# A bf16 copy of the convolution's output, made in three pieces by two engines

## The chip, the cores and the metric

One Trainium2 chip, eight cores, each running the same program on one batch element; the cores do not talk to each other. The time of a run is the device time of the slowest core in microseconds. Each core has five engines with a queue of instructions of its own: TensorE (PE, matrix products), VectorE (DVE), ScalarE (ACT, functions by table), GpSimd (POOL) and SyncE (SP, which here starts DMA transfers). They meet only at semaphores: an instruction can wait until a counter has reached a value, and can raise one when it is done.

## What is computed

A layer with two groups of heads over 2048 latent tokens of width 1024, preceded by 256 context tokens. The part that this change is about, cut from the reference:

```
zx = project(x, sh_x, sc_x, norm_g, w_in)          # RMSNorm, modulation, one wide projection
xa, ga, u, v, gb = split_proj(zx)
xc = short_conv(xa, conv_w, conv_b)                 # 4 taps along the tokens
# per direction (forward, backward) and per head of 128 channels:
r = sigmoid(xc @ wa + ba);  i = sigmoid(xc @ wx + bx)
a = exp(-8 r softplus(-lam))
u_ = sqrt(1 - a*a) * (i * xc)
h = scan(a, u_)                                     # h_t = a_t h_(t-1) + u_t
y_lru = (h_forward + h_backward) * silu(ga)
y_sgu = gelu(u) * mixed(layernorm(gelu(v))) * silu(gb)
out = rmsnorm(x + g_x * (concat(y_lru, y_sgu) @ w_out), final_g)
```

The context's tokens run through the same scans ahead of the latent ones, which is why a row of the scan has 256 + 3 + 2048 = 2307 columns.

## The kernel before

The program of a core has three parts. A **prologue** loads and converts weights, normalises and transposes the tokens, projects `v` and computes the convolution of head 0. Then a **loop over eight heads** h = 0..7 of 128 channels each, written out in the same order for each head. Then an **output part**: 16 groups of 128 tokens, each multiplied with the output weights on TensorE (L891), scaled and normalised by VectorE and ScalarE and stored.

Everything is ordered by hand: each engine runs its own list (`pe_program`, `act_program`, `dve_program`, `pool_program`, `sync_program`), and there is no scheduler. PSUM is four pairs of banks of 1024 columns; a table (`fill`, `former`) says which product goes to which pair and whose reading must be over first.

In a head, the **names and lines** are these.

- `xa` (L835) is the projection that feeds the convolution, three pieces of 770 columns. The taps: ScalarE does the first (`act_tap`, L365, PSUM to `xc`), VectorE adds the other three (`dve_conv`, L549), so nine instructions for three pieces.
- The **bf16 copy** of `xc`, `xcb`, is what TensorE multiplies with the gate weights. VectorE makes it in one instruction of 2307 columns (`dve_cast`, L556).
- The **gates** (`pe_gate`, L876): 12 products j = 0..11 of 1024, 1024 and 259 columns, twelve because of two gates, two directions and three pieces. They go to two pairs of PSUM in turn, and ScalarE reads each with a tanh (`act_gate`, L411). Between them TensorE computes `gb` in four halves of eight products (L846). The pair into which the first half of `gb` is written was that of `ga`, piece 0, so this half waits until ScalarE has read that (`act_ga`, L396).
- ScalarE then makes `a` (`act_a`, L421), its square (`act_a2`, L429), the two gelus of `u` (`act_u`, L390, in a buffer `sp` that VectorE's `dve_gg`, L600, must have read before the second is written), and the roots (`act_root`, L436).
- VectorE in a head: the two products with the roots (`dve_u`, L568), the scans (L575 to L582), sum and product for `y` (L588, L595), the products with `xc` for this head's gates (`dve_w`, L562), then for the second group of heads `dve_gg`, `dve_mix`, `dve_fin` twice (L600, L605, L612), then the nine instructions of the next head's convolution and the copy.

So head h+1's convolution and copy stand at the end of VectorE's list for head h, and the roots of head h stand on ScalarE between and behind the taps of head h+1. The first product of the gates of each head carries the wait for the copy. At the end of the heads, TensorE's output part waits for ScalarE's gelu of `u` (`act_u` of head 7), and its second part for six loads of stored results of the earlier heads (L256), which SP issues when TensorE has finished `u` of head 7.

Of the kernel before, what the change touches and what calls it, by code (L numbers as in the profile page):

```python
# [9 lines left out]
AF = mybir.ActivationFunctionType  # L10
# [15 lines left out]
NV = 2307  # L26
# [8 lines left out]
def build_nc():  # L35
# [36 lines left out]
    with contextlib.ExitStack() as es:  # L72
# [3 lines left out]
        def sem(name):  # L76
            return es.enter_context(nc.semaphore(name))
# [15 lines left out]
        with contextlib.ExitStack() as s1:  # L93
# [12 lines left out]
        xc = sb(es, "xc", NQ, F32)  # L106
        xcb = sb(es, "xcb", NQ, BF16)
# [38 lines left out]
            "g_idz", "g_ident", "g_ones", "g_negh", "g_pad", "g_rstd", "g_vrs", "g_ors")]  # L146
        a_cs, a_e1, a_sp, a_ssq, a_xm, a_gv, a_tap, a_gb, a_u, a_ga, a_gate, a_a, a_a2, a_sq, a_osq = [sem(n) for n in (
            "a_cs", "a_e1", "a_sp", "a_ssq", "a_xm", "a_gv", "a_tap", "a_gb", "a_u", "a_ga", "a_gate", "a_a", "a_a2", "a_sq", "a_osq")]
        v_cst, v_csb, v_mod, v_gm, v_ms, v_xs, v_xm, v_gx, v_bt, v_bst, v_mv, v_ve, v_vh = [sem(n) for n in (
# [210 lines left out]
        def act_tap(e, h, i):  # L360
            f0 = fpair("xa", h, i)
            e.wait_ge(p_xa, 3 * h + i + 1)
            if h >= 1 and i == 0:
# [3 lines left out]
                         scale=par[:, P_CW + h * 4 + 1:P_CW + h * 4 + 2], bias=par[:, P_CB + h:P_CB + h + 1]).then_inc(a_tap)  # L367

        def act_v(e, n):
            e.wait_ge(p_v, n + 1)  # L370
            if n >= 4:
                e.wait_ge(v_vh, n - 3)
            e.activation(out=gv[:, (n % 4) * D:(n % 4 + 1) * D], in_=pslice(fpair("v", n, 0), 1024), func=AF.Gelu_apprx_tanh).then_inc(a_gv)
# [86 lines left out]
        def act_program(e):  # L460
# [14 lines left out]
            for g in range(1, 9):  # L475
                if g >= 2:
                    act_v(e, 2 * g - 3)
                if g == 5:
                    e.wait_ge(d_conv, 32)
                    act_tap(e, 0, 0)  # L480
                if g == 7:
                    act_tap(e, 0, 1)
# [18 lines left out]
            for h in range(8):  # L501
# [17 lines left out]
                if h < 7:  # L519
# [6 lines left out]
                    act_root(e, h, 0)  # L526
                    act_tap(e, h + 1, 2)
                    act_root(e, h, 1)
                else:
                    act_root(e, h, 0)  # L530
# [21 lines left out]
        def dve_cast(e, h):  # L552
            e.wait_ge(v_cv, 9 * h + 9)
            if h >= 1:
                e.wait_ge(p_gate, 12 * h)
            e.tensor_copy(out=xcb[:, 0:NV], in_=xc[:, 0:NV]).then_inc(v_xcb)  # L556

# [308 lines left out]
        def pe_gate(e, h, j):  # L866
            gate, d, q = 1 - j // 6, j // 3 % 2, j % 3
            c0, c1 = GPIECES[q]
            if j == 0:
                e.wait_ge(v_xcb, h + 1)  # L870
                e.wait_ge(d_wg[h % 2], 16 * (h // 2 + 1))
            c = pe_free(e, "g", h, j)
# [184 lines left out]
```

## Time and profile before

| | |
|---|---|
| runs of the kernel | 611.22 us median of 3 (610.36 to 611.6) |
| the profiled execution, its own time | 611.58 us |
| its spans, first to last instruction, cores 0 to 7 | 610.0, 607.3, 608.2, 608.5, 608.9, 609.1, 608.0, 608.5 us |
| busy on core 0, the slowest | PE 494.0 us (81%), DVE 483.3 (79%), ACT 387.6 (64%), POOL 70.3 (12%) |
| chain that ended last, by engine | PE 39%, DVE 22%, issue 20%, ACT 10%, DMA 7% |
| eight copies L556 | 10.9 us of VectorE, 1364 ns each |
| TensorE's wait for them | 30.9 us in 7 waits |

The shares are means over three parts with different limits. In the slices of the page VectorE is at 9 tenths or more all through the loop over the heads (from about 190 to 490 us), and TensorE is at 9 tenths or more in the output part behind it. All rows below are of core 0 where nothing else is said; times in them count from the start of the span.

### The profile page before, as it was taken

Reading aid. Unit: us, or ns where it says so; the run is one execution under the profiler, and the core shown is the slowest. Engines: PE = TensorE matmul, PEld = TensorE weight load, DVE = VectorE, ACT = ScalarE, POOL = GpSimd, SP = SyncE. Lnnn points to the kernel's source line nnn. Section 1 sums busy time; section 2 is a strip of 40 time slices with the busy share of each in tenths; the row PEclk is TensorE's granted clock in tenths of the full one; section 3 lists DMA queues with packets and bytes.
Section 4 is the critical chain, followed back from the end, with each engine's and each line's share of the span. In section 5 each row is a group of like instructions: output and inputs, shape, how many; then the busy total and the mean of one; then the engine's idle time right before and its main releaser. Section 6 shows DMA issues by size and latency. Waiting matters only on the chain.

```text
span 610.0 us, 7573 instructions; the slowest of 8 cores (607.3 to 610.0 us)
## 1 busy us (share of the span) xinstructions
PE 494.0 (81%) x2498; PEld 237.7 (39%) x2498; DVE 483.3 (79%) x461; ACT 387.6 (64%) x385; POOL 70.3 (12%) x105
## 2 busy tenths in 40 slices
PE   0137879999897896896897897888878699999993
PEld 0133546554353352352342343343433344444441
DVE  2342897986359999999999999999999898775554
ACT  2125674633988988987987997897897960222111
POOL 0002333212101111110110100110000000110001
PEclk9996897999998998998998998998998999999997
DMA  7999998002413226931338831421400475564422
GB/s 185 340 333 308 231 225 142 1 1 53 44 18 35 26 54 75 149 43 19 61 36 86 130 35 17 69 27 18 69 1 1 136 228 189 196 229 164 167 107 103
DMA packets 55254, 66.37 MB, mean 109 GB/s; under 512 B 40304, under 2 KB 40304, under 8 KB 55152
## 3 DMA queue, kind: packets, MB, share of 16 engines
q1 hardware_dynamic: 15408, 49.89, 24.2%
q0 software_dynamic: 39808, 15.99, 24.0%
q8 instruction: 21, 0.34, 0.2%
q14 instruction: 17, 0.14, 0.1%
HBM read 69.81 MB, written 14.16 MB: 138 GB/s over the span
## 4 chain that ended last, share of the span: by engine, by line
PE 39%; DVE 22%; issue 20%; ACT 10%; DMA 7%; SPq 1%; DVEq 0%; ACTq 0%; POOLq 0%; POOL 0%
PE ps L891 18%; PE ps L825 8%; PE ps L846 6%; DVE ti L582 4%; DVE ti L562 4%; DMA adaW<-w_in 4%; DVE xc L549 4%; DMA adaW<-ada_w 3%; DVE ti L568 3%; PE ps L904 2%; ACT a L421 2%; DVE ti L588 2%; PE ps L835 2%; ACT tr L429 2%; ACT L436 1%
## 5 line engine op out<-in xcount | busy, mean ns | idle before, releaser
L846 PE MATMUL ps<-xmT,wr 128*128 128x512 bf16 x768 | 183.8, 394 | 6.9 <-ACT tr L411 6.7
L846 PEld LDWEIGHTS ps<-xmT,wr 128*128 128x128 bf16 x768 | 76.5, 100 | 105.6 <-issue 25.0
L876 PE MATMUL ps<-xcb,wg 128*128 128x512 bf16 (+1 forms) x160 | 45.6, 385 | 43.0 <-DVE xcb L556 30.9
L549 DVE SCALAR_TENSOR_TENSOR xc<-ps,par,xc 128x770 f32<-128x770 f32 x72 | 72.7, 1018 | 8.0 <-ACT xc L365 2.4
L835 PE MATMUL ps<-xmT,wr 128*128 128x388 bf16 x384 | 65.8, 327 | 5.5 <-ACT sp L390 4.9
L825 PE MATMUL ps<-W,xmT 128*128 128x512 bf16 x256 | 61.7, 400 | 8.4 <-DVE W L650 5.4
L891 PE MATMUL ps<-W,V 128*128 128x512 bf16 x256 | 61.2, 386 | 4.3 <-ACT sp L390 4.2
L277 POOL DMA_DIRECT2D wr<-w_in x32 | 28.8, 900 | 253.0 <-PE ps L846 199.1
L411 ACT ACTIVATE ti<-ps,der 128x1024 f32<-128x1024 f32 (+1 forms) x48 | 41.4, 901 | 19.6 <-PE ps L876 19.6
L835 PEld LDWEIGHTS ps<-xmT,wr 128*128 128x128 bf16 x384 | 36.5, 97 | 33.0 <-issue 8.6
L891 PE MATMUL ps<-ti,xmT 128*128 128x512 bf16 x192 | 46.7, 379 | 0.0
L562 DVE SCALAR_TENSOR_TENSOR ti<-ti,xc 128x2307 f32<-128x2307 f32 x16 | 40.3, 2556 | 7.6 <-ACT ti L411 7.6
L411 ACT ACTIVATE tr<-ps,der 128x1024 f32<-128x1024 f32 (+1 forms) x48 | 39.8, 906 | 4.1 <-PE ps L876 4.1
L876 PEld LDWEIGHTS ps<-xcb,wg 128*128 128x128 bf16 x160 | 13.9, 100 | 72.0 <-issue 65.5
L825 PEld LDWEIGHTS ps<-W,xmT 128*128 128x128 bf16 x256 | 25.8, 102 | 40.5 <-issue 14.6
L568 DVE TENSOR_TENSOR ti<-ti,tr 128x2307 f32<-128x2307 f32 x16 | 40.3, 2555 | 1.4 <-ACT tr L436 1.4
L539 ACT ACTIVATE gub<-tr 128x1024 f32<-128x1024 f32 x8 | 8.5, 1056 | 49.3 <-DVE tr L793 49.3
L891 PEld LDWEIGHTS ps<-W,V 128*128 128x128 bf16 x256 | 25.2, 99 | 36.0 <-issue 7.1
L429 ACT ACTIVATE tr<-tr,der 128x2307 f32<-128x2307 f32 x16 | 36.9, 2305 | 0.8
L421 ACT ACTIVATE a<-tr,der 128x2307 f32<-128x2307 f32 x16 | 37.0, 2311 | 0.2
L582 DVE TENSOR_TENSOR_SCAN ti<-a,ti 128x2048 f32<-128x2048 f32 x8 | 35.9, 4485 | 0.8
L577 DVE TENSOR_TENSOR_SCAN ti<-a,ti 128x2048 f32<-128x2048 f32 x8 | 35.9, 4484 | 0.8
(89 smaller groups left out, 666.9 us busy)
## 6 DMA issues: line engine op xcount, KB each, us to landing
xin<-x SPq DMA_DIRECT2D x16, 512.0 KB, 11.6
wr<-w_in POOLq DMA_DIRECT2D x32, 256.0 KB, 4.5
out<-tr SPq DMA_DIRECT2D x16, 512.0 KB, 2.9
adaW<-ada_w SPq DMA_DIRECT2D x4, 1024.0 KB, 11.9
V<-ada_w SPq DMA_DIRECT2D x4, 1024.0 KB, 21.2
adaW<-w_in SPq DMA_DIRECT2D x4, 1024.0 KB, 21.1
gub<-x SPq DMA_DIRECT2D x8, 512.0 KB, 4.2
a<-x SPq DMA_DIRECT2D x8, 512.0 KB, 4.1
```

Of the source, the lines that this page charges most:

```text
L411: e.activation(out=dst[:, c0:c1], in_=pslice(fpair("g", h, j), c1 - c0), func=AF.Tanh, scale=0.5, bias=der[:, hbo + col:hbo + col + 1]).th ...
L421: e.activation(out=a[:, 0:NV], in_=tr[:, 0:NV], func=AF.Exp, scale=der[:, Q_CH + col:Q_CH + col + 1], bias=der[:, Q_CH + col:Q_CH + col + ...
L429: e.activation(out=tr[:, 0:NV], in_=tr[:, 0:NV], func=AF.Exp, scale=der[:, Q_CL + col:Q_CL + col + 1], bias=der[:, Q_CL + col:Q_CL + col + ...
L549: e.scalar_tensor_tensor(out=xcp, in0=src[:, :, tp:tp + 385], scalar=par[:, P_CW + h * 4 + tp:P_CW + h * 4 + tp + 1], in1=xcp, op0=ALU.mul ...
L562: e.scalar_tensor_tensor(out=ti[:, 0:NV], in0=ti[:, 0:NV], scalar=1.0, in1=xc[:, 0:NV], op0=ALU.add, op1=ALU.mult).then_inc(v_w)
L568: e.tensor_tensor(out=ti[:, 0:NV], in0=ti[:, 0:NV], in1=trs[s % 2][:, 0:NV], op=ALU.mult).then_inc(v_u)
L582: e.tensor_tensor_scan(out=ti[:, XO:NV][:, ::-1], data0=a[:, XO:NV][:, ::-1], data1=ti[:, XO:NV][:, ::-1], initial=ti[:, 0:1], op0=ALU.mul ...
L825: i = e.matmul(pslice(c + hf * 512, 512), lhsT=xmT[:, k * XP + o:k * XP + o + 128], rhs=W16[:, k * 1024 + hf * 512:k * 1024 + (hf + 1) * 5 ...
L835: m = e.matmul(pslice(c + b * 512, 388), lhsT=wr[:, k * 128:(k + 1) * 128], rhs=xmT[:, k * XP + o:k * XP + o + 388], start=(k == 0), stop= ...
L846: m = e.matmul(pslice(c + b * 512, 512), lhsT=wr[:, slot * 1024 + k * 128:slot * 1024 + (k + 1) * 128], rhs=xmT[:, k * XP + o:k * XP + o + ...
L876: m = e.matmul(pslice(c + q0 - c0, q1 - q0), lhsT=wg2[:, wo:wo + 128], rhs=xcb[:, q0:q1], start=True, stop=True)
L891: m = e.matmul(pslice(opair(tg) + hf * 512, 512), lhsT=lt, rhs=wo[:, o:o + 512], start=(first and kc == kcs[0]), stop=(last and kc == kcs[ ...
```

## The change

The copy `xcb` is made in three pieces of 770, 770 and 767 columns. The first two are made by ScalarE, the last by VectorE. For head 0 the two stand in ScalarE's prologue (at g = 6 and g = 8); for head h+1 the first stands between the third tap and the second root, and the second behind the second root. VectorE's instruction keeps its place and its waits and shrinks from 2307 to 767 columns. TensorE's first gate product j = 0 waits for ScalarE's two pieces, the second, j = 1, for VectorE's.

```diff
+        def act_cast(e, h, i):
+            e.wait_ge(v_cv, 9 * h + 3 * i + 3)
+            if h >= 1:
+                e.wait_ge(p_gate, 12 * h)
+            e.activation(out=xcb[:, 770 * i:770 * i + 770], in_=xc[:, 770 * i:770 * i + 770], func=AF.Copy).then_inc(a_xcb)
...
                 if g == 5:
                     e.wait_ge(d_conv, 32)
                     act_tap(e, 0, 0)
+                if g in (6, 8):
+                    act_cast(e, 0, g // 2 - 3)
                 if g == 7:
                     act_tap(e, 0, 1)
...
                     act_root(e, h, 0)
                     act_tap(e, h + 1, 2)
+                    act_cast(e, h + 1, 0)
                     act_root(e, h, 1)
+                    act_cast(e, h + 1, 1)
...
-            e.tensor_copy(out=xcb[:, 0:NV], in_=xc[:, 0:NV]).then_inc(v_xcb)
+            e.tensor_copy(out=xcb[:, 1540:NV], in_=xc[:, 1540:NV]).then_inc(v_xcb)
...
             if j == 0:
+                e.wait_ge(a_xcb, 2 * h + 2)
+            if j == 1:
                 e.wait_ge(v_xcb, h + 1)
+            if j == 0:
                 e.wait_ge(d_wg[h % 2], 16 * (h // 2 + 1))
```

ScalarE's list at the end of head 0, before: the taps of head 1 are L365, the square of `a` L429, the roots L436, the silu of `ga` of head 1 L396, the first two tanhs L411.

```order
L365 ACTIVATE xc<-ps,par 128x770
L429 ACTIVATE tr<-tr,der 128x2307
L365 ACTIVATE xc<-ps,par 128x770
L436 ACTIVATE tr<-tr 128x2307
L365 ACTIVATE xc<-ps,par 128x770
L436 ACTIVATE tr<-tr 128x2307
L396 ACTIVATE ystg<-ps 128x1024
L411 ACTIVATE ti<-ps,der 128x1024 x2
```

The same place now. The lines have moved by a few: L435 is the square, L442 the roots, L402 the silu, L417 the tanhs; L373 is the new copy.

```order
L365 ACTIVATE xc<-ps,par 128x770
L435 ACTIVATE tr<-tr,der 128x2307
L365 ACTIVATE xc<-ps,par 128x770
L442 ACTIVATE tr<-tr 128x2307
L365 ACTIVATE xc<-ps,par 128x770
L373 ACTIVATE xcb<-xc 128x770
L442 ACTIVATE tr<-tr 128x2307
L373 ACTIVATE xcb<-xc 128x770
L402 ACTIVATE ystg<-ps 128x1024
L417 ACTIVATE ti<-ps,der 128x1024 x2
```

The second root has one copy ahead of it, the silu and the tanhs have two.

TensorE's list where head 1 begins, before, with the semaphores that each row waits on: L876 are the gates, L846 behind them the first half of `gb`.

```order
L876 MATMUL ps<-xcb,wg 128x512 [waits v_xcb,d_wg1,v_cv]
L876 MATMUL ps<-xcb,wg 128x512
L876 MATMUL ps<-xcb,wg 128x512 [waits v_cv]
L876 MATMUL ps<-xcb,wg 128x512
L846 MATMUL ps<-xmT,wr 128x512 [waits a_ga,d_rgb]
```

And now (L889 are the gates, L856 is `gb`).

```order
L889 MATMUL ps<-xcb,wg 128x512 [waits a_xcb,d_wg1,v_cv]
L889 MATMUL ps<-xcb,wg 128x512
L889 MATMUL ps<-xcb,wg 128x512 [waits v_xcb,v_cv]
L889 MATMUL ps<-xcb,wg 128x512
L856 MATMUL ps<-xmT,wr 128x512 [waits a_ga,d_rgb]
```

Nothing has changed its place; the wait for VectorE's piece has gone from the first gate to the second, and the first waits for ScalarE. The half of `gb` waits for the silu of `ga` (a_ga) as it did.

## Rows read from the trace of the kernel before

**Rows 1.** One period: us, busy us of PE, PEld, DVE, ACT, POOL, clock, DMA share, GB/s.

```profile
324.57:368.75 44.18, 36.39 (x180) 16.78 (x180) 42.10 (x27) 38.33 (x33) 4.31 (x5) 0.96 0.72 89
```

**Rows 2.** Timeline of VectorE, end of a head: start us, length us, instruction, [idle before].

```profile
314.31 9.79 DVE L549 SCALAR_TENSOR_TENSOR xc<-ps,par,xc 128x770 f32<-128x770 f32 x9
...
324.27 1.37 DVE L556 CAST xcb<-xc 128x2307 bf16<-128x2307 f32 x1 [0.17 <-DVE xc L549]
...
345.72 5.03 DVE L562 SCALAR_TENSOR_TENSOR ti<-ti,xc 128x2307 f32<-128x2307 f32 x2
350.66 1.22 DVE L600 TENSOR_TENSOR gub<-gub,sp 128x1024 f32<-128x1024 f32 x1
```

**Rows 3.** Timeline of VectorE: last part of the convolution for head 7, and its copy.

```profile
453.36 3.27 DVE L549 SCALAR_TENSOR_TENSOR xc<-ps,par,xc 128x770 f32<-128x770 f32 x3 [0.44 <-ACT xc L365]
456.80 1.36 DVE L556 CAST xcb<-xc 128x2307 bf16<-128x2307 f32 x1 [0.17 <-DVE xc L549]
```

**Rows 4.** Timeline of ScalarE, the stretch of rows 2.

```profile
319.75 0.98 ACT L365 ACTIVATE xc<-ps,par 128x770 f32<-128x770 f32 x1
...
322.76 1.28 ACT L396 ACT_TABLE_LOAD   x1
324.06 1.02 ACT L396 ACTIVATE ystg<-ps 128x1024 bf16<-128x1024 f32 x1
326.77 2.12 ACT L411 ACTIVATE ti<-ps,der 128x1024 f32<-128x1024 f32 x2 [1.69 <-PE ps L876]
...
330.65 1.60 ACT L411 ACTIVATE ti<-ps,der 128x259 f32<-128x259 f32 x2 [0.84 <-PE ps L876]
...
349.05 1.02 ACT L390 ACTIVATE sp<-ps 128x1024 f32<-128x1024 f32 x1
351.97 1.02 ACT L390 ACTIVATE sp<-ps 128x1024 f32<-128x1024 f32 x1 [1.90 <-DVE gub L600]
```

**Rows 5.** Timeline of TensorE where a head begins.

```profile
326.00 1.48 PE L876 MATMUL ps<-xcb,wg 128*128 128x512 bf16 x4 [4.29 <-DVE xcb L556]
327.27 3.17 PE L846 MATMUL ps<-xmT,wr 128*128 128x512 bf16 x8
```

**Rows 6.** Timeline of VectorE, copies: head 1 on core 0; heads 1 and 7 on core 5.

```profile
191.75 1.36 DVE L556 CAST xcb<-xc 128x2307 bf16<-128x2307 f32 x1 [0.17 <-DVE xc L549]
...
188.95 1.36 DVE L556 CAST xcb<-xc 128x2307 bf16<-128x2307 f32 x1 [0.17 <-DVE xc L549]
...
455.90 1.36 DVE L556 CAST xcb<-xc 128x2307 bf16<-128x2307 f32 x1 [0.17 <-DVE xc L549]
```

**Rows 7.** Groups of instructions: xcount, busy us, mean ns of one, idle before.

```profile
L646 DVE CAST xmT<-adaW 128x2048 bf16<-128x2048 f32 x4 | 4.9, 1227 | 11.7 <-DMA adaW<-ada_w 11.7
...
L447 ACT ACTIVATE W<-adaW 128x2048 bf16<-128x2048 f32 x2 | 3.8, 1914 | 4.6 <-DMA adaW<-w_in 4.6
```

**Rows 8.** Stretches behind that wait, as rows 1; the granted clock is third from the end.

```profile
328.00:330.00 2.00, 2.00 (x6) 0.70 (x5) 2.00 (x2) 1.81 (x2) 0.00 (x0) 0.54 1.99 218
330.00:332.00 2.00, 2.00 (x12) 0.97 (x10) 1.90 (x3) 1.34 (x2) 0.00 (x0) 1.00 0.00 0
```

**Rows 9.** Timelines of ScalarE in the prologue and of VectorE in head 0.

```profile
120.16 1.02 ACT L373 ACTIVATE adaW<-ps 128x1024 f32<-128x1024 f32 x1 [2.43 <-PE ps L825]
...
173.95 1.23 DVE L600 TENSOR_TENSOR gub<-gub,sp 128x1024 f32<-128x1024 f32 x1 [12.30 <-ACT sp L390]
```

**Rows 10.** Timeline of TensorE, head 7 and the start of the output part.

```profile
460.18 3.27 PE L846 MATMUL ps<-xmT,wr 128*128 128x512 bf16 x8
...
487.00 12.12 PE L891 MATMUL ps<-W,V 128*128 128x512 bf16 x48 [4.16 <-ACT sp L390]
```

**Rows 11.** Line L256, the last two of its six loads, and their times to landing.

```profile
L256 SPq DMA_DIRECT2D xmT<-yspill x2: 543/582/620, 484.2 to 484.9; - x2
...
DMA to landing us min/median/max: 12.8/13.4/14.0
```

**Rows 12.** Timeline of TensorE, a wait in the prologue.

```profile
51.48 4.42 PE L825 MATMUL ps<-W,xmT 128*128 128x512 bf16 x10 [3.04 <-ACT W L447]
```

More of the change, by code:

```diff
@@ L146, in build_nc @@
             "g_idz", "g_ident", "g_ones", "g_negh", "g_pad", "g_rstd", "g_vrs", "g_ors")]
-        a_cs, a_e1, a_sp, a_ssq, a_xm, a_gv, a_tap, a_gb, a_u, a_ga, a_gate, a_a, a_a2, a_sq, a_osq = [sem(n) for n in (
-            "a_cs", "a_e1", "a_sp", "a_ssq", "a_xm", "a_gv", "a_tap", "a_gb", "a_u", "a_ga", "a_gate", "a_a", "a_a2", "a_sq", "a_osq")]
+        a_cs, a_e1, a_sp, a_ssq, a_xm, a_gv, a_xcb, a_tap, a_gb, a_u, a_ga, a_gate, a_a, a_a2, a_sq, a_osq = [sem(n) for n in (
+            "a_cs", "a_e1", "a_sp", "a_ssq", "a_xm", "a_gv", "a_xcb", "a_tap", "a_gb", "a_u", "a_ga", "a_gate", "a_a", "a_a2", "a_sq", "a_osq")]
         v_cst, v_csb, v_mod, v_gm, v_ms, v_xs, v_xm, v_gx, v_bt, v_bst, v_mv, v_ve, v_vh = [sem(n) for n in (
```

## The prediction

> **What bounds the kernel now.** I read the page first, then the stretches by head, then the three timelines of one head side by side, and last the places where the loop begins and ends. The page says that VectorE is saturated from about 190 to 490 us and TensorE behind that, so the copy is to be judged in the first of these parts. The stretch of one head [rows 1] lasts 44.18 us; VectorE is busy for 42.10 of them, ScalarE for 38.33. What VectorE lacks is made of waits of 0.17 us between dependent instructions of its own, as the one ahead of the copy [rows 2], and of one small wait for another engine: where the convolution for head 7 ends, its last three instructions start 0.44 us late, released by ScalarE's third tap [rows 3]. So two rings have nearly the same length. The first is VectorE's own list. The second runs on VectorE from the last piece of the convolution over copy, products, scans and L562 to the gelu product L600 (350.66), then over ScalarE (second gelu at 351.97, which waited for L600, then a, tap, square, tap, root, third tap) and back into the convolution [rows 2, 4]. The copy is in both.
>
> A third ring could become the bound: ScalarE's list alone. Between the third tap and the first gelu of `u` (349.05 to 350.07) it waits for TensorE, 1.69 us ahead of the first tanh and 0.84 us ahead of the third [rows 4]. The gelu's reader L600 starts at 350.66, which is 0.59 us after it; a release between these engines takes about 0.17 us, as between VectorE's own, so the third ring has 0.42 us to spare. TensorE waits 4.29 us for the copy in each head [rows 5], but it has slack there and hurts only through the tanhs.
>
> The copies of heads 1 and 7 start at 191.75 and 456.80: six periods of 44.17 us [rows 3, 6]. On core 5 they start at 188.95 and 455.90, so 44.49 us each: there the third ring is at the limit already.
>
> **The change part by part.** I count from C, the end of the convolution, 314.31 + 9.79 = 324.10 [rows 2].
>
> VectorE's copy. Before, 2307 columns take 1.364 us [rows 6]; a copy of the same kind with 2048 columns takes 1.227 [rows 7]. That is 0.137 us for 259 columns, 0.53 ns each, so 767 columns take 1.364 - 1540 x 0.00053 = 0.55 us. Saved: 0.82 us a head. Bounds: at least 0.45 us, a third of the whole; at most 9.79 / 9 = 1.09 us, what a two-input instruction of 770 columns takes [rows 2], if the short copy lost its speed. I take 0.55, by the two rows of the same kind; the bounds make the saving 0.27 to 0.91.
>
> ScalarE's two copies. The nearest rows: a copy of 2048 columns takes 1.914 us [rows 7], which by length alone would be 0.72 for 770 columns; a tap of 770 columns takes 0.98 [rows 4] and has a scale and a bias to fetch. I take 0.86, the middle, and 1.7 us for both. The Trainium skill (ScalarE: Activation LUTs, section What ACT_TABLE_LOAD costs) gives 186 ns and 0.833 ns per element for an ACTIVATE with immediate operands, and 93 ns of overlap with the next; by the page two copies would delay what is behind them by an estimated 1.5 us instead of 1.7, and the third ring would have 0.2 us more. The tap's row bears out that such a length is near 0.9 us; the page's split has no row here.
>
> What the copies delay. The third tap is ahead of them, so the second ring is untouched but for VectorE's shorter copy. The second root ends at C - 1.34 now (the table load behind it starts at 322.76) and at C - 0.5 then; its reader is the second product L568, behind VectorE's copy and a first product, at about C + 3. So it costs nothing. Behind it, the silu of `ga` ended at C + 0.98 and will end at C + 2.7. The first tanh started at C + 2.67 because it waited for the gates [rows 4], so it does not move; the 1.69 us are filled.
>
> TensorE. The first gate started at C + 1.90 [rows 5]. Now it needs ScalarE's second piece, done at C - 0.5 + 0.86 = C + 0.35; with the 0.36 us that the release took before (copy's end 325.64 to 326.00) it starts at C + 0.7, 1.2 us sooner. VectorE's piece ends at C + 0.17 + 0.55, in time for the second gate. But the first half of `gb` has to wait for the silu of `ga`, so it cannot start before C + 2.8; it started at C + 3.17 [rows 5]. TensorE's lead shrinks from 1.2 to 0.4 us, unless the clock returns sooner. In the stretch behind the wait the granted clock is 0.54, the lower level for nearly all of it, then 1.00 [rows 8]: eight products take 3.17 us there. As the first product now comes 1.2 us sooner, up to 0.8 us of this can come back. So the third tanh and all that follows on ScalarE come 0.4 to 1.2 us sooner against C.
>
> The third ring then: 0.42 to spare, less 0.82 because VectorE comes sooner to L600, plus 0.4 to 1.2: 0.0 to 0.8 us. It just holds, and VectorE's list stays the bound: 43.35 us a head.
>
> Head 0. ScalarE's copies in the prologue fall among waits for TensorE of 2.43 us [rows 9], of which there are several; cover gone, they would cost 1.7 us once. VectorE's shorter copy gains nothing there: VectorE waits 12.30 us later in head 0 for ScalarE's gelu [rows 9], which hangs on TensorE's products. Cost and gain zero.
>
> The end. The convolution for head 7 ends at 453.36 + 3.27 = 456.63. From the gates of head 7 to the output part the chain is TensorE and ScalarE: the output part waits 4.16 us for the gelu of head 7 [rows 10]. So here counts not the 0.82 but the lead of the third ring: `gb` starts at C + 3.55 now [rows 10] and at C + 2.8 then, 0.75 us, at most 1.2; I take 0.9. Behind it TensorE works 12.12 us to 499.12 and then needs the six loads, of which the last is issued at 484.9 and lands after 14.0 us, at 498.9 [rows 11]: 0.2 us before it is needed. These are issued when TensorE has done `u`, which moves by the same 0.9, so they neither help nor hurt; but a larger gain than this is soon cut off.
>
> **Sum**, against the profiled execution with its span of 610.0 and its time of 611.58 (1.58 around it): six periods from the copy of head 1 to the convolution for head 7, 6 x 0.82 = 4.9, and 0.9 at the end: 5.8 us. 611.58 - 5.8 = 605.8. The profiled execution was 0.36 over the median of the runs, so 605.4 us.
>
> **The rivals.**
>
> *ScalarE becomes the bound.* Each copy costs as much as the tap, 0.98, and the clock returns no sooner. Then `gb` starts at C + 3.05, the lead is 0.1, the third ring lacks 0.3 us, and a head gains 0.5: 3.1 for six, 0.5 at the end, 611.22 - 3.6 = 607.6. For it: core 5 is at that limit now. Against it: both at their bounds.
>
> *The clock stays up.* TensorE's wait shrinks from 4.3 to about 3.1 us; if the clock no longer fell, `gb` would be done before ScalarE asks, and the end would gain up to 2.5 instead of 0.9, cut to some 2 by the loads. The heads gain nothing more on core 0. 604.2. Against it: behind a wait of 3.04 us ten products took 4.42 [rows 12], 0.44 each, twice what they take in L891's 48 for 12.12. The Trainium skill (TensorE: Matmul & The Clock Gate, section What's actually happening) says that an array without work is put back to half rate and that work releases it; by that rule a shorter wait has the better chance to keep the clock, and the time would be the 604.2 us worked out here.
>
> *VectorE's short copy is slow.* At 1.09 us the saving is 0.27 a head: 1.6, and 0.9 at the end: 608.7.
>
> *Nothing to measure.* Something shown only weakly in the trace (the third tap later by a half microsecond through the new semaphore traffic, the loads at the end) eats the gain: 610.5 to 611.5.
>
> *Slower.* The copy function evicts the root's table. Then three more table loads of 1.28 us [rows 4] stand around the two copies and the second root. All of it reaches the silu of `ga` and so `gb`; the third ring grows by 3.85 over its 43.35: 3.03 us a head over now, 18 for six, 3 at the end, 632 us. It decides from 0.8 us of extra delay on, where a head is back at 44.17. Against it: the taps between the roots bring no load, and the copies L447 in the prologue stand between squares without one.
>
> **How the numbers follow.** Chances: the forecast 0.60, ScalarE the bound 0.15, clock up 0.10, slow short copy 0.05, nothing 0.06, slower 0.04. The forecast's own range is 604.6 to 606.6. The first three cases hold 0.85, so the range goes from 603.8 to 607.9, which takes in their ends. About 0.2%, 1.2 us, is what a measurement of this kernel can tell from no change. Faster by more: 0.60 + 0.15 + 0.10 + 0.05 = 0.90; within: 0.06; slower: 0.04.
>
> **What would show it.** VectorE's copy at 0.55 us, eight times; ScalarE's at 0.86, sixteen, with no table load beside them. Starts of VectorE's copies 43.35 us apart on core 0, with no wait of the gelu product for the gelu. The first tanh straight behind the silu. The first gate about 0.7 us after the convolution's end, then a second wait of TensorE, for the silu, ahead of `gb`. The output part 5.8 us sooner. A wait of the gelu product for the gelu of 0.3 us or more in most heads would prove the first rival, granted clocks near 1.00 behind the gates the second.

## The result, and the profile after

| | before | after |
|---|---|---|
| median of the runs | 611.45 us (11) | 609.35 us (11; 608.3 to 610.18) |
| ratio, with its 95% interval | | 0.9967 [0.9958, 0.9977] |
| the profiled execution | 611.58 us | 609.54 us |
| mean span of the eight cores | 608.56 us | 606.74 us |
| six periods, copy of head 1 to copy of head 7, mean of the cores | 266.11 us | 265.16 us |
| from the end of the convolution for head 7 to the end, mean of the cores | 153.23 us | 152.25 us |

The change makes the kernel 2.0 us faster (0.33%), where 5.8 us were forecast. The part ahead of the loop's periods is as long as before (189.22 and 189.33 us in the mean). The end gained 0.98 us, close to the 0.9 of the forecast. The six periods gained 0.95 us in place of 4.9: the loop's term of the sum failed. The end has the size that was forecast, but not from what was forecast; the section on the prediction shows it. In some executions the cores of one die show a lower clock and take some per cent longer; every ratio here leaves these out.

The page of after, its head, its busy times and the shares of the chain that ended last:

```profile
span 608.0 us, 7627 instructions; the slowest of 8 cores (602.9 to 608.0 us)
...
PE 503.5 (83%) x2498; PEld 237.6 (39%) x2498; DVE 477.3 (78%) x461; ACT 398.3 (66%) x401; POOL 69.8 (11%) x105
...
PE 52%; ACT 24%; issue 10%; DMA 7%; DVE 6%; SPq 1%; ACTq 0%; DVEq 0%; POOLq 0%; POOL 0%
```

VectorE has 6.0 us less to do than before, in the loop 0.8 us a head, as meant. But its share of the chain fell from 22% to 6%, and TensorE's and ScalarE's together rose from 49% to 76%. VectorE is no longer what the loop runs at.

The profiled core is core 5 now, and the rows below are its rows. The six stretches from the start of VectorE's copy in one head to that in the next, heads 1 to 7 (columns as in [rows 1]):

```profile
189.34:232.72 43.38, 36.22 (x180) 16.48 (x180) 41.30 (x27) 39.57 (x35) 5.14 (x6) 0.96 0.34 41
232.72:277.42 44.70, 39.08 (x180) 17.42 (x180) 41.40 (x27) 39.66 (x35) 4.25 (x5) 0.89 0.64 84
277.42:322.09 44.67, 39.08 (x180) 17.32 (x180) 41.39 (x26) 39.55 (x35) 4.80 (x6) 0.89 0.31 39
322.09:365.46 43.37, 36.21 (x180) 16.53 (x180) 41.30 (x26) 39.66 (x35) 4.30 (x5) 0.96 0.80 90
365.46:410.35 44.89, 39.20 (x180) 17.50 (x180) 41.39 (x26) 39.66 (x35) 4.26 (x5) 0.89 0.30 38
410.35:454.98 44.63, 39.10 (x180) 17.34 (x180) 41.39 (x27) 39.66 (x35) 1.75 (x2) 0.89 0.22 30
```

Read the first number of each row, then PE busy and the clock. Two of the six have the 43.37 us that were forecast, with clock 0.96. Four have 44.6 to 44.9, with the same work on every engine, but TensorE takes 2.9 us longer over its 180 products and its mean clock is 0.89. Core 0 shows the same two kinds: 44.10, 43.37, 44.87, 44.48, 43.38, 44.92. Core 7, whose span is 602.9 us, has only one that is over 44.1.

So the comparison to make is a short head beside a long one. With C for the end of the convolution, as in the prediction, C is 321.92 in the head that lasts 43.37 us. TensorE and ScalarE there:

```profile
322.43 1.67 PE L889 MATMUL ps<-xcb,wg 128*128 128x512 bf16 x4 [2.49 <-ACT xcb L373]
...
324.26 2.11 ACT L417 ACTIVATE ti<-ps,der 128x1024 f32<-128x1024 f32 x2
...
324.61 2.59 PE L856 MATMUL ps<-xmT,wr 128*128 128x512 bf16 x8 [0.52 <-ACT ystg L402]
...
327.04 0.71 PE L889 MATMUL ps<-xcb,wg 128*128 128x259 bf16 x3
...
327.41 1.60 ACT L417 ACTIVATE ti<-ps,der 128x259 f32<-128x259 f32 x2
...
329.63 1.02 ACT L388 ACTIVATE gub<-ps 128x1024 f32<-128x1024 f32 x1 [0.61 <-PE ps L856]
...
345.81 1.02 ACT L396 ACTIVATE sp<-ps 128x1024 f32<-128x1024 f32 x1
```

In the long head that follows the first short one, C is 232.55; the last two rows are the gelu and, on VectorE, the product that waits for it:

```profile
233.02 1.19 PE L889 MATMUL ps<-xcb,wg 128*128 128x512 bf16 x4 [3.16 <-ACT xcb L373]
...
235.24 3.57 PE L856 MATMUL ps<-xmT,wr 128*128 128x512 bf16 x8 [1.03 <-ACT ystg L402]
...
238.61 1.28 PE L889 MATMUL ps<-xcb,wg 128*128 128x259 bf16 x3
...
239.13 0.48 ACT L417 ACTIVATE ti<-ps,der 128x259 f32<-128x259 f32 x1 [1.22 <-PE ps L889]
...
240.04 1.11 ACT L417 ACTIVATE ti<-ps,der 128x1024 f32<-128x1024 f32 x1 [0.43 <-PE ps L889]
...
242.25 1.02 ACT L388 ACTIVATE gub<-ps 128x1024 f32<-128x1024 f32 x1 [1.10 <-PE ps L856]
...
258.43 1.02 ACT L396 ACTIVATE sp<-ps 128x1024 f32<-128x1024 f32 x1
...
259.62 1.23 DVE L610 TENSOR_TENSOR gub<-gub,sp 128x1024 f32<-128x1024 f32 x1 [1.23 <-ACT sp L396]
```

Both heads start alike against C: the gates at C + 0.5, `gb` (L856) at C + 2.7. Then the first half of `gb` and the gates behind it start 2.43 us apart in one (324.61 to 327.04) and 3.37 in the other (235.24 to 238.61), and the products behind go on slower. Up to L388 ScalarE waits once in the short head, for 0.61 us, and three times in the long one, for 2.75 us. The first gelu of `u` ends at C + 24.91 in one and at C + 26.90 in the other; VectorE asks for it at about C + 25.6. One is in time by 0.7 us, the other is late by 1.2 us.

What differs is the clock. The stretches of the long head, from the gates on:

```profile
233.00:235.00 2.00, 1.19 (x4) 0.24 (x4) 2.00 (x2) 1.99 (x3) 0.00 (x0) 0.73 1.34 128
235.00:240.00 5.00, 4.76 (x12) 1.77 (x13) 4.89 (x4) 3.39 (x4) 0.00 (x0) 0.50 1.00 115
240.00:242.00 2.00, 2.00 (x9) 0.85 (x8) 2.00 (x1) 1.11 (x1) 0.00 (x0) 0.82 1.06 154
```

and of the short one:

```profile
323.00:324.00 1.00, 1.00 (x3) 0.15 (x1) 1.00 (x1) 0.99 (x2) 0.00 (x0) 0.50 2.42 239
...
326.00:327.00 1.00, 1.00 (x6) 0.39 (x4) 1.00 (x1) 1.00 (x2) 0.00 (x0) 0.96 0.00 0
```

0.50 is 1.2 GHz, 1.00 is 2.4 GHz. In the short head the clock is back at 326.1, C + 4.2; in the long one at 240.7, C + 8.2. In the kernel before it was back at C + 5.7 in the head of [rows 8], which is one of core 0; on its cores 2 to 6 it was back at C + 6.6 to 7.3. The same reading for eight of the twelve heads of cores 0 and 7 (time of the return, then the head's length) shows that the length follows the return:

| the clock is back at 1.00 at | C + 3.8 | C + 4.2 | C + 5.3 | C + 6.3 | C + 7.0 | C + 7.7 | C + 8.2 | C + 8.6 |
|---|---|---|---|---|---|---|---|---|
| length of the head, us | 43.37 | 43.38 | 43.44 | 43.70 | 44.10 | 44.48 | 44.87 | 44.92 |

Of the other four, two repeat a column and two are off it by 0.1 us: C + 4.5 gave 43.51, with 0.70 us for VectorE's copy itself, and C + 8.3 gave 44.76.

In all 56 heads (heads 1 to 7 of the eight cores) the clock fell, at some point between C and C + 3, and stayed low for 3.4 us (18 heads) or for 6.8 us (38). The forecast needed a return by about C + 5. Which of the two it was went with the place of the fall: a fall between C + 0.2 and C + 0.85 lasted 3.4 us in all 15 heads, one between C + 0.9 and C + 1.85 lasted 6.8 us in 34 of 35 (of the other six, the four at C + 0.1 lasted 6.8 us, those at C + 1.9 and C + 2.9 lasted 3.4). The kernel before has both lengths too: all 19 falls at C + 1.5 or later lasted 3.4 us, all 37 at C + 0.5 or earlier lasted 6.8.

### The profile page after: what moved, and what is told of

It reads as the page before. It is cut to its first block, busy times and chain, and to the rows that moved or that the text cites. A ratio compares the mean times of both kernels' runs of the same rounds, so it can differ in the third digit from the quotient of the medians.

```text
span 608.0 us, 7627 instructions; the slowest of 8 cores (602.9 to 608.0 us)
## 1 busy us (share of the span) xinstructions
PE 503.5 (83%) x2498; PEld 237.6 (39%) x2498; DVE 477.3 (78%) x461; ACT 398.3 (66%) x401; POOL 69.8 (11%) x105
## 3 DMA queue, kind: packets, MB, share of 16 engines
q1 hardware_dynamic: 15408, 49.89, 24.9%
## 4 chain that ended last, share of the span: by engine, by line
PE 52%; ACT 24%; issue 10%; DMA 7%; DVE 6%; SPq 1%; ACTq 0%; DVEq 0%; POOLq 0%; POOL 0%
PE ps L904 18%; PE ps L856 15%; PE ps L835 6%; PE ps L845 6%; DMA adaW<-w_in 4%; ACT tr L442 4%; ACT tr L417 4%; PE ps L889 3%; ACT tr L435 3%; ACT a L427 3%; DMA adaW<-ada_w 2%; ACT xc L365 2%; PE ps L917 2%; ACT L427 1%; ACT xcb L373 1%
## 5 line engine op out<-in xcount | busy, mean ns | idle before, releaser
L856 PE MATMUL ps<-xmT,wr 128*128 128x512 bf16 x768 | 195.0, 411 | 12.1 <-ACT tr L417 6.7
L856 PEld LDWEIGHTS ps<-xmT,wr 128*128 128x128 bf16 x768 | 78.4, 103 | 121.2 <-issue 47.6
L889 PE MATMUL ps<-xcb,wg 128*128 128x512 bf16 (+1 forms) x160 | 47.5, 395 | 30.3 <-ACT xcb L373 18.3
L845 PEld LDWEIGHTS ps<-xmT,wr 128*128 128x128 bf16 x384 | 36.9, 97 | 28.5 <-issue 3.5
L417 ACT ACTIVATE ti<-ps,der 128x1024 f32<-128x1024 f32 (+1 forms) x48 | 41.3, 901 | 10.0 <-PE ps L889 9.8
L417 ACT ACTIVATE tr<-ps,der 128x1024 f32<-128x1024 f32 (+1 forms) x48 | 39.7, 906 | 4.4 <-PE ps L889 4.4
L889 PEld LDWEIGHTS ps<-xcb,wg 128*128 128x128 bf16 x160 | 14.0, 102 | 60.8 <-issue 55.5
L435 ACT ACTIVATE tr<-tr,der 128x2307 f32<-128x2307 f32 x16 | 36.9, 2306 | 0.8
```

The costliest lines, as they stand in the source:

```text
L417: e.activation(out=dst[:, c0:c1], in_=pslice(fpair("g", h, j), c1 - c0), func=AF.Tanh, scale=0.5, bias=der[:, hbo + col:hbo + col + 1]).th ...
L435: e.activation(out=tr[:, 0:NV], in_=tr[:, 0:NV], func=AF.Exp, scale=der[:, Q_CL + col:Q_CL + col + 1], bias=der[:, Q_CL + col:Q_CL + col + ...
L845: m = e.matmul(pslice(c + b * 512, 388), lhsT=wr[:, k * 128:(k + 1) * 128], rhs=xmT[:, k * XP + o:k * XP + o + 388], start=(k == 0), stop= ...
L856: m = e.matmul(pslice(c + b * 512, 512), lhsT=wr[:, slot * 1024 + k * 128:slot * 1024 + (k + 1) * 128], rhs=xmT[:, k * XP + o:k * XP + o + ...
L889: m = e.matmul(pslice(c + q0 - c0, q1 - q0), lhsT=wg2[:, wo:wo + 128], rhs=xcb[:, q0:q1], start=True, stop=True)
```

## The experiments

Three groups, each sent with the kernel before on its own chip, so the ratios compare and the medians less so. Two kernels of the second group gave no ratio and were timed again in the third.

**First group: take the low clock away, or ScalarE's copies.** `fill12` puts twelve further products into TensorE's list ahead of the wait for ScalarE's pieces. They repeat a half of `ga` that is computed right behind them and overwrites them.

```diff
             pe_half(e, "ga", h, i, 0, 3, d_rga)
+            if h >= 1 and i == 1:
+                for r in range(12):
+                    e.matmul(pslice(c + 512, 512), lhsT=wr[...], rhs=xmT[...], start=True, stop=True)
             pe_half(e, "ga", h, i, 1, 3, d_rga).then_inc(p_ga)
```

> The changed kernel, with twelve more products of 512 columns on TensorE just ahead of the second half of ga, piece 1, of heads 1 to 7 (they write where that half then writes, so the result is the same). They take 2.6 us of the 2.3 to 3.2 us in which TensorE waits for ScalarE's copy. Theory 1, the clock: in four of six periods the granted clock is at its lower level for some 7 us behind the gates of a new head, ScalarE's gelu of u comes 1.2 to 1.5 us late, and VectorE waits. With TensorE at work through the wait the clock stays up in most heads, all periods become 43.4 us and the time about 604 us (609.4 less four times 1.3). Theory 2, the copies alone: ScalarE's list is too long by the two copies whatever the clock; nothing changes, 609.4. Theory 3, the second wait of TensorE for the silu of ga pulls the clock down by itself: it falls as before, 608 to 609.4.

Measured: ratio 0.9899 [0.9886, 0.9912], 606.22 us beside 612.54 of before on that chip. All six periods of every core are 43.37 us, and their sum is 260.25 in the mean, 4.9 less than after. One of them on core 0, and the products where a head begins:

```profile
191.13:234.49 43.36, 37.55 (x192) 17.32 (x192) 41.29 (x26) 39.44 (x35) 4.26 (x5) 1.00 0.32 40
```

```profile
321.63 1.02 PE L896 MATMUL ps<-xcb,wg 128*128 128x512 bf16 x4 [0.34 <-issue]
...
323.76 1.89 PE L856 MATMUL ps<-xmT,wr 128*128 128x512 bf16 x8 [1.11 <-ACT ystg L402]
```

Twelve products more, and 1.5 us less of busy time than a long head of after. The second wait is still there (1.11 us), but with at most 0.6 us of a first wait ahead of it the clock stays at 1.00 and `gb`'s eight products take 1.89 us. With the clock held up the loop's sum is 5.9 us below that of before. The copy has 4.8 of them, next to the 4.9 of the forecast: that is the distance to `before_fill18` below, which has the long copy and the clock held up too. The other 1.1 are what the low clock cost the kernel before.

`fill12_hole` also fills the second wait, with four products: the two of the second gate, j = 1, twice over ahead of their turn:

```diff
+            for r in range(4 if h >= 1 and j == 1 else 0):
+                e.matmul(pslice(c + 512 * (r % 2), 512), lhsT=wg2[:, wo:wo + 128], rhs=xcb[...], start=True, stop=True)
             for q0 in range(c0, c1, 512):
```

> As fill12, and the two products of the second gate are done twice more ahead of their counted time (four products, 0.9 us), which fills the second wait of TensorE, for the silu of ga, of 0.4 to 1.1 us. Theory 1: as fill12, about 604 us, perhaps 0.5 less. Theory 3, the second wait counts: here, and only here, the clock stays up and the time is about 604. Theory 2: 609.4.

Measured: 0.9881 [0.9863, 0.9898], periods 43.37, their sum 260.26, the tail 152.70. Once the first wait is filled the second costs nothing that can be told apart.

`before_fill18` is the kernel before with eighteen such products in its longer wait.

> The kernel before, with eighteen such products (3.9 us) in its wait of 4.3 us for VectorE's copy. Theory 1: the cores whose periods are 44.4 to 44.75 us come down to 44.17; the slowest core had 44.17 already and gains only at the end, where the gates of head 7 run at the higher clock: 1 to 2 us, 609.5 to 610.5. Theory 2: no change, 611.4.

Measured: 0.9999 [0.9989, 1.0008], where a gain of 1 to 2 us was expected. The clock is 0.97 to 0.99, and every period on every core is now the 44.17 us of VectorE's list; in the kernel before cores 2 to 6 had 44.4 to 44.75.

```profile
189.76:233.94 44.18, 39.23 (x202) 18.23 (x201) 42.10 (x27) 38.11 (x33) 4.26 (x5) 1.00 0.32 39
```

The loop's sum falls by 1.06 us in the mean, to 265.05, but the mean span by 0.45 only, and the slowest core by nothing: at the end TensorE waits 1.0 to 3.9 us for the loads of xmT, and the tail is as long as before (153.35). So the clock alone, without the shorter copy, gives nothing to the kernel before; and the 0.42 us to spare that the prediction read from core 0 [rows 2, 4] were not there on the cores 2 to 6.

`short_only` is the kernel before with VectorE's copy cut to the last 767 columns in heads 1 to 7 and nothing of ScalarE's; two thirds of the copy are left out.

```diff
-            e.tensor_copy(out=xcb[:, 0:NV], in_=xc[:, 0:NV]).then_inc(v_xcb)
+            c0 = 1540 if h >= 1 else 0
+            e.tensor_copy(out=xcb[:, c0:NV], in_=xc[:, c0:NV]).then_inc(v_xcb)
```

> The kernel before with VectorE's copy cut to its last 767 columns for heads 1 to 7, and no copy by ScalarE: the first 1540 columns of the bf16 copy stay those of head 0, so the gates of heads 1 to 7 are computed from wrong data (what is left out: two thirds of the copy). It has VectorE's saving, a first gate about 0.8 us sooner than before, a silu of ga that is early, and so no second wait of TensorE. Theory 1 in the form that the second wait matters, and theory 2: periods of 43.4 us in all heads, 605 us. If the earlier start of the gates alone is enough to draw out the lower clock, periods of 44 to 44.7 again, 607 to 609.

Measured: 0.9919 [0.9906, 0.9931]. On each core one to three of the six periods are 44.1 to 44.2, the rest 43.37; the sum is 261.51.

```profile
190.07:233.44 43.37, 36.38 (x180) 16.81 (x180) 41.29 (x27) 38.27 (x33) 5.14 (x6) 0.96 0.33 41
...
276.81:320.97 44.16, 38.59 (x180) 17.48 (x180) 41.39 (x26) 38.33 (x33) 4.80 (x6) 0.88 0.32 39
```

The low clock reaches VectorE here too, without ScalarE's copies, but less often and with less (0.7 to 0.85 us in place of up to 1.5). Here `gb` starts between C + 1.95 and C + 2.76, straight behind the gates; in after always at C + 2.70, behind its wait. In 14 heads here the clock fell between C + 1.3 and C + 1.6, and it was back 3.4 us later in all of them; in after a fall between C + 0.9 and C + 1.85 lasted 6.8 us in 34 of 35. The clock is the cause; ScalarE's copies, by holding `gb` back, raise its price.

**Second group: the other rivals.** `copies_unused` is the kernel before with ScalarE's two copies added at their places, written where nobody reads them, and with the waits that keep that buffer safe.

```diff
+                    act_cast(e, h + 1, 0)
                     act_root(e, h, 1)
+                    act_cast(e, h + 1, 1)
```

> The kernel before, whole, with ScalarE's two copies of 770 columns added at the places of the change, but written to a buffer that nobody reads; TensorE waits for VectorE's full copy as before. So it has the cost on ScalarE without the gain on VectorE. Theory 2, the copies alone lengthen ScalarE's ring: VectorE waits for the gelu in most heads and the time is 3 to 5 us over before (ratio 1.005 to 1.008). Theory 1, they only fill the wait ahead of the first tanh, and what counts is when TensorE's gates start and what the clock then does: ratio 1.000 within 0.001, mean clock as before, near 0.947.

The first timing gave no ratio. The second:

> The kernel before with ScalarE's two copies added and not used, timed again, since the first time gave no usable ratio; its profile had the periods of the kernel before. Theory 1: ratio 0.999 to 1.001. Theory 2, the copies alone cost what was missing, 3 to 4 us: 1.005 to 1.007.

Measured: 0.9999 [0.9989, 1.0008]; the sum of the periods is 266.25, before 266.11. Three cores have 44.17, the others up to 44.9, as in the kernel before; one of the long ones on core 0, and TensorE at its end, where the next begins (that one lasts 44.63):

```profile
190.38:235.27 44.89, 37.35 (x180) 17.21 (x180) 42.19 (x27) 39.78 (x35) 5.13 (x6) 0.92 0.32 39
```

```profile
237.00 1.86 PE L887 MATMUL ps<-xcb,wg 128*128 128x512 bf16 x4 [4.47 <-DVE xcb L567]
238.65 3.62 PE L857 MATMUL ps<-xmT,wr 128*128 128x512 bf16 x8
```

1.7 us more of ScalarE's work a head cost nothing by themselves while VectorE makes the whole copy, which speaks against ScalarE's load as the cause.

`one_piece` gives ScalarE the first piece only; VectorE copies 1537 columns, and the first gate waits for both.

```diff
-                    act_cast(e, h + 1, 1)
...
-            e.tensor_copy(out=xcb[:, 1540:NV], in_=xc[:, 1540:NV]).then_inc(v_xcb)
+            e.tensor_copy(out=xcb[:, 770:NV], in_=xc[:, 770:NV]).then_inc(v_xcb)
...
-                e.wait_ge(a_xcb, 2 * h + 2)
-            if j == 1:
+                e.wait_ge(a_xcb, h + 1)
                 e.wait_ge(v_xcb, h + 1)
```

> The change halved: ScalarE makes the first piece only, between the third tap and the second root; VectorE makes the other 1537 columns (about 0.96 us, a saving of 0.41 a head); the first gate waits for both. The silu of ga then ends 1.8 us after the convolution instead of 2.7, the gates start at 1.4 instead of 0.7 to 1.0, and TensorE has no second wait. Theory 1: VectorE's list bounds most periods at 43.77, with a few a little longer; ratio 0.995 to 0.997. Theory 2: half the cost and half the gain, 0.998.

Measured: 0.9994 [0.9979, 1.0009], where 0.995 to 0.998 was expected. Three cores have 43.77 in their first three periods and two in their first two; all other periods are 44.0 to 44.5. Here is core 0 where a head of 44.28 begins.

```profile
365.37 1.87 PE L887 MATMUL ps<-xcb,wg 128*128 128x512 bf16 x4 [4.06 <-DVE xcb L565]
367.03 3.62 PE L855 MATMUL ps<-xmT,wr 128*128 128x512 bf16 x8
```

With one long wait and no second, `gb` takes 3.62 us all the same and the gelu ends at C + 26.5. The sum of the periods is 265.02 in the profiled execution, 1.1 below before, but the ratio shows nothing: less copying on ScalarE and half of the gain on VectorE come to nothing that the runs can tell from before.

`both_ahead` puts both copies ahead of the second root.

```diff
+                    act_cast(e, h + 1, 1)
                     act_root(e, h, 1)
-                    act_cast(e, h + 1, 1)
```

> The change with both of ScalarE's copies ahead of the second root. The first gate can then start about 1.5 us before the end of the convolution, the second waits for VectorE's piece until 1.1 us behind it, and the first half of gb for the silu of ga as in the change. TensorE's pause is cut in three with a little work between. Theory 1: what counts is how long the lower clock lasts behind the gates; if short pieces of work do not hold the clock up, periods as in the change and a ratio of 0.996 to 0.998; if they do, all at 43.4 and 0.990. Theory 2: as the change, 0.997, with no change of the clock.

Measured: 0.9986 [0.9970, 1.0002], where 0.996 to 0.998 was expected; periods of 43.5 to 45.0, with a sum of 264.51.

```profile
186.80 0.59 PE L889 MATMUL ps<-xcb,wg 128*128 128x512 bf16 x2 [0.27 <-issue]
...
189.33 0.59 PE L889 MATMUL ps<-xcb,wg 128*128 128x512 bf16 x2 [1.94 <-DVE xcb L566]
...
191.04 3.57 PE L856 MATMUL ps<-xmT,wr 128*128 128x512 bf16 x8 [1.12 <-ACT ystg L402]
```

The gates start ahead of C, so the one wait becomes shorter ones, of 0.27, 1.94 and 1.12 us, none near 3 us. `gb` still takes 3.57 us. The earlier start of the gates gives no gain that the ratio shows as long as `gb` cannot follow.

`hole_only` is after with the four repeated products in the second wait alone, without the twelve.

> The changed kernel with the second gate's two products done twice more (four products), which fills TensorE's second wait, for the silu of ga, and leaves the first, for ScalarE's copy. If the second wait is what draws out the lower clock: periods as in the kernel with the short copy alone, 43.4 with a few of 44.2, and a ratio near 0.992. If the first wait and the earlier start do it: periods of 44.5 to 44.9 in four of six as in the changed kernel, ratio 0.996 to 0.997.

Again no ratio the first time. The second:

> The kernel that fills only TensorE's second wait (four repeated products ahead of the second gate's own), timed again, since the first time gave no usable ratio. Its profile had all six periods at 43.4 us on the cores of an undisturbed die. If the second wait is what costs the gain: ratio 0.990 to 0.992, some 3 us below the changed kernel. If not: as the changed kernel.

Measured: 0.9908 [0.9892, 0.9923]; the sum of the periods is 260.77. All are 43.37 us but three on core 1, at 44.4, and one on core 3. Core 0, where a head begins, and two stretches, one of them that of another head:

```profile
320.79 0.59 PE L891 MATMUL ps<-xcb,wg 128*128 128x512 bf16 x2 [2.48 <-ACT xcb L373]
321.31 1.69 PE L888 MATMUL ps<-xcb,wg 128*128 128x512 bf16 x4
322.79 1.06 PE L891 MATMUL ps<-xcb,wg 128*128 128x512 bf16 x2
323.64 2.54 PE L856 MATMUL ps<-xmT,wr 128*128 128x512 bf16 x8
```

```profile
190.39:233.75 43.36, 37.17 (x184) 17.10 (x184) 41.29 (x26) 39.60 (x35) 5.13 (x6) 0.96 0.36 41
232.00:236.00 4.00, 1.94 (x8) 0.64 (x8) 3.72 (x4) 3.97 (x5) 1.23 (x2) 1.00 0.77 55
```

This decides between the two waits. The first is as long as in after (2.48 us here, 3.13 in the head of the second stretch, through which the clock stayed at 1.00). Only the pause between the gates and `gb` is gone or short, and with it 4.4 of the 4.9 us by which `fill12` is below after. `gb` starts no sooner than C + 2.7, and at C + 3.3 where the repeats themselves ran at 0.50 (first fence); what is gained is the speed behind. On cores 0 and 7 the clock did not fall at all in two heads of seven, and was back by C + 5 in the others. On core 1 the three heads at 44.4 are those in which it was low until C + 6.4: a filled second pause makes the late return rarer and does not exclude it. Over all 56 heads it did not fall in 15, and the falls between C + 0.9 and C + 1.85, where after had 6.8 us, lasted 3.4 us in all 15 cases; core 0 has one of them in the head of the first fence, with the clock back at C + 4.6 (324.9):

```profile
325.00:329.00 4.00, 4.00 (x21) 1.88 (x20) 3.90 (x3) 2.96 (x5) 0.00 (x0) 1.00 1.13 127
```

**Last group.** `after_again` is the changed kernel once more.

> The changed kernel itself, on the chip of the next three, so that they can be set against it. Expected as measured before: a ratio of 0.996 to 0.997 to the kernel before, four of six periods over 44 us, and a first half of gb of 3.37 us in these heads.

Measured: 0.9972 [0.9961, 0.9983], with the same long and short heads in the same places on core 0 (44.06, 43.36, 44.87, 44.47, 43.37, 44.92), but not on every core: core 1 had 44.07, 43.38, 44.84, 44.48, 43.38, 44.91 and has 44.97, 43.50, 43.48, 43.70, 44.11, 43.38 now. In its head 1 the clock fell at C + 0.1 then and falls at C + 1.7 now.

`fill_tail` is `fill12_hole` with two more edits at the end: VectorE makes the last factors ahead of its scan 14, and TensorE takes the products of the output that need no late load ahead of those that do.

```diff
-            dve_scan(e, 14)
             dve_gg(e, 7, 1)
             dve_mix(e, 7, 1)
             dve_fin(e, 7, 1)
+            dve_scan(e, 14)
...
             pe_out(e, 1, sgu[7:], False, False)
+            e.wait_ge(v_fin, 16)
+            pe_out(e, 3, sgu, True, False)
...
-            e.wait_ge(v_fin, 16)
-            pe_out(e, 3, sgu + lru[:7], True, False)
+            pe_out(e, 3, lru[:7], False, False)
```

> Both waits filled, and the end reordered for the wait of up to 3.6 us on the six loads that these kernels have: VectorE finishes the second half of the gMLP product of head 7 ahead of the scan of that head, and TensorE multiplies token group 3 with the second half of the weights (16 products, 3.5 us) ahead of the wait for the loads instead of behind it. If the loads bound the end of the filled kernels, this gives back 2 to 3.5 us: 602 to 604 us, ratio 0.983 to 0.986. If something else bounds it (VectorE's last y), ratio 0.988 as without it.

Measured: 0.9857 [0.9841, 0.9873], 603.49 us beside 612.36: the best version, about 7 us below after. The wait for the loads, first in `fill12_hole` and then here, both core 0:

```profile
490.72 1.46 PE L913 MATMUL ps<-ti,xmT 128*128 128x512 bf16 x6 [2.96 <-DMA xmT<-yspill]
```

```profile
PE ps L913 <- DMA xmT<-yspill: 0.4, 1, 0.4
```

The tail falls from 152.70 to 150.46 us in the mean, and the periods stay (260.23).

## Why the prediction was wrong

**VectorE's copy: right.** 564 ns, eight times; 0.55 was forecast. A short copy keeps its speed.

**ScalarE's copies: right.** Sixteen of 833 ns (831 to 838) in place of 0.86, and no table load beside them; in the timeline of a head the only one is still the silu's. The Trainium skill (ScalarE: Activation LUTs, section What ACT_TABLE_LOAD costs) gives 186 ns and 0.833 ns per element for immediate operands, 827 ns here, an estimate that the row bears out.

```profile
321.20 0.83 ACT L373 ACTIVATE xcb<-xc 128x770 bf16<-128x770 f32 x1
322.05 1.28 ACT L402 ACT_TABLE_LOAD   x1
...
323.34 1.02 ACT L402 ACTIVATE ystg<-ps 128x1024 bf16<-128x1024 f32 x1
```

**The starts on TensorE: right.** First gate at C + 0.5 (forecast 0.7), the silu of `ga` ending at C + 2.4 (2.7), then a second wait, `gb` at C + 2.7 (2.8). The first tanh stands straight behind the silu.

**The step that failed** is "So the third tanh and all that follows on ScalarE come 0.4 to 1.2 us sooner against C". Core 0 before had its gelu ready at C + 25.97. In the two short heads of core 0 in after it is ready at C + 24.8 and C + 24.9, 1.0 to 1.2 us sooner, inside the forecast. In its four long heads it is ready at C + 26.3 to 27.1, 0.3 to 1.2 us later. The working took the clock's low stretch as something that starts with the gates and would move with them, so that an earlier start could only bring some of it back. It had written down that TensorE gets a second wait, and gave it no price. The runs show its price: with this wait, behind the first and four products, the clock is back at C + 7 to C + 8.6 in the long heads of core 0, where it was back at C + 5.2 to 6.1 before; with the same first wait and the second filled, nearly all heads are short (`hole_only2`).

**The third ring, hence: wrong in four heads of six.** "It just holds" had 0.0 to 0.8 us for a margin; on core 5 it has 0.7 in a short head and lacks 1.2 in a long one. Of the 48 periods of all cores 30 are over 44 us. So the loop gave 0.95 of 4.9 us. The lower bound of that margin also came from core 0 alone. The prediction had seen that core 5 was at the limit (44.49 us a head), and used this only as an argument for a rival; `before_fill18` shows that five cores stood there because of the clock.

**The first rival** named ScalarE's ring as the bound and had its sign in the profile, a wait of the product for the gelu of 0.3 us or more in most heads, but with another cause, copies of 0.98 us, and 0.3 us for a size. The copies are cheaper than that, and `copies_unused2` shows them to cost nothing alone. Its 607.6 us was still too low by nearly 2.

**The second rival** expected the shorter first wait to keep the clock up. The wait did shrink, to 2.2 to 3.2 us, and the clock fell nonetheless, in all 56 heads. It stayed up where one of the waits was filled, always in `fill12`, in 15 heads of 56 in `hole_only2`. The argument against this rival took the 48 products in 12.12 us for products at the full clock. They are not: 0.44 us is 1.75 times their 0.25, and they have a low stretch of their own, as the rows of core 6 below show; 48 at the full clock take 10.52 us. The Trainium skill (TensorE: Matmul & The Clock Gate, section What's actually happening) says that an array without work is put back to half rate and work releases it; I had applied that to the first wait alone, where the runs show that the second belongs to it.

**The short copy at 1.09 us, the evicted table:** not seen.

**Head 0: right but for 0.3 us.** From copy to copy head 0 takes 46.34 us in the mean of the cores in place of 46.06, a small cost where zero was forecast. The start of the loop's periods moved by 0.1 us (189.22 and 189.33).

**The end: 0.98 for 0.9, and that is luck.** The forecast was that the gelu of head 7 comes 0.9 us sooner against C, and the output part with it. In the mean of the cores that gelu ended at C + 30.25 before and ends at C + 30.29 now; the output part starts at C + 30.39 and at C + 30.43. There is no lead, for the same reason as in the loop: in head 7 the clock is back at C + 7.8 to 8.2 only. The gain is behind this point. The output part opens with 48 products. Before, they took 12.0 to 12.2 us on every core, counted to the products behind them; now they take 10.4 to 10.5 us on six cores and 12.0 on cores 4 and 5, in the mean 1.2 less. Waits for the loads take back 0.2 of it. Core 6 before, with the clock in their first part:

```profile
485.20 12.19 PE L891 MATMUL ps<-W,V 128*128 128x512 bf16 x48 [4.16 <-ACT sp L390]
...
485.00:489.00 4.00, 3.80 (x10) 1.42 (x11) 3.83 (x4) 2.41 (x4) 0.00 (x0) 0.57 1.01 306
```

and after:

```profile
485.64 10.52 PE L904 MATMUL ps<-W,V 128*128 128x512 bf16 x48 [2.58 <-ACT sp L396]
...
485.64:489.64 4.00, 4.00 (x19) 1.85 (x20) 3.83 (x5) 2.56 (x3) 0.00 (x0) 1.00 1.02 293
```

The wait ahead of them is 2.58 us in place of 4.16 because TensorE comes to it later: the 32 products ahead take 8.64 us instead of 7.07, with a low stretch of their own. Behind the shorter wait the clock stays up on six cores and falls on two; why on these two, no run shows.

That "a larger gain than this is soon cut off" by the six loads came true: in `fill12`, `fill12_hole` and `before_fill18` TensorE waits 0.4 to 3.9 us for them on every core. In `fill12` the output part starts at C + 27.9, 2.5 us sooner than before, and the end is only 0.8 us shorter.

**Sum by measured terms**, in means over the cores: -0.11 ahead of the loop, 0.95 in it, 0.98 behind, 1.82 us of span. The two profiled executions differ by 2.04 us, the medians by 2.1.

**Open:** why the clock falls where it does in a head. Heads of both kinds have the same starts against C, and what tells a return at C + 4 from one at C + 8 is the place of the fall, as counted above. That place moves from head to head: on core 0 it is 1.0 us later behind a head of 43.37 us and 0.1 to 0.6 us earlier behind one of 44.5 to 44.9, so that short heads lead to long ones and back. No run here changed the place of the fall alone.

## What to carry to other kernels

When a change starts an engine's work sooner, look for what its next instruction waits for: an early start in front of a fixed wait makes a second pause, and on TensorE two pauses with little work between can bring the full clock back later than the one long pause they replace (at C + 8.7 at the latest here, C + 7.3 in these heads before). Check a term that came out right by its parts too: the end of this kernel gained what was forecast from another cause. If a ring that runs through TensorE has less than a microsecond to spare, read its margin on all cores, and price it at both clock levels. A few repeated products in the pause are a cheap experiment, and here also the better kernel.

## What the runs showed of the hardware that was not expected

- The granted clock fell with waits of TensorE of 2.2 to 3.2 us, and with 1.94 and 1.12 us around some gates (`both_ahead`: `gb` in 3.57 us). With four 512-column products in the second pause it stayed at 1.00 through waits of 3.1 us in 15 heads of 56.
- The same 48 products took 12.19 us behind a pause of 4.16 us and 10.52 behind one of 2.58 (core 6, before and after).
- The granted clock stood at 0.50 for five us in which TensorE was 95% busy (235.00 to 240.00), behind a pause of 1.03 us with four products ahead of it.
- Work without use can be free or better: twelve products more a head, and TensorE's busy time in a period is 37.6 us, where a long head of after has 39.1 and a short one 36.2.
